# Probabilities scaled on GpSimd before they are turned, instead of outputs scaled after the product with V

## The chip, the cores and the metric

One core of a Trainium2 chip runs the whole program. The time is the device time of one execution in microseconds, as the median of several. Five engines work in parallel, each through its own queue in order: TensorE (PE, with PEld for its weight loads), VectorE (DVE), ScalarE (ACT), GpSimd (POOL) and SyncE (SP), which only issues DMAs. They meet through semaphores.

## The reference, cut to what matters

The program is one step of a two-layer backbone on 128 context tokens and 256 latent tokens: mixers (state-space heads and attention in layer 0, grouped-query attention in layer 1), each followed by a mixture of experts. The change lies in the attention of both layers:

```
def one_block(qi):
    s = jnp.einsum('bqgrd,bkgd->bgrqk', qi, k, preferred_element_type=jnp.float32) * scale
    p = jax.nn.softmax(s, axis=-1).astype(v.dtype)
    return jnp.einsum('bgrqk,bkgv->bqgrv', p, v)
```

Layer 0 has 8 heads with 96 features in queries and keys, layer 1 has 16 heads with 64; V has 64 in both. The 128 context tokens see only themselves. Each of the two blocks of 128 latent tokens sees 384 keys: 128 from a cache and 256 of its own. Everything is float32. Whether the inverse of a row's sum multiplies the probabilities or the finished output row makes no difference but for rounding.

## The kernel before, in words

The kernel places every instruction by hand; no scheduler reorders it. The work of an attention is cut into **units**: one head and one tile of 128 query tokens. `unit(u)` (L247) gives head and tile: six units in a row are a **pair** of heads, first both heads for tile 0 (128 keys), then both for tile 1, then both for tile 2 (384 keys each). Layer 0 has 24 units in 4 pairs, layer 1 has 48 in 8 pairs.

A unit goes through these steps. TensorE writes its scores with queries on the partitions into a bank of PSUM (L542). VectorE takes the negated maximum of each row (L1540). ScalarE takes the exponential into one of six buffers P and, in the same instruction, the row's sum, which a second record (ACTIVATION_READ_ACCUMULATOR) reads out (L1094); its semaphore is `e_ready`. TensorE turns the probabilities in blocks of 128x128 (L549), so that keys lie on the partitions, and ScalarE (L1102, even units) or VectorE (L1547, odd units) copies them to the buffer PT. When all six units of a pair are there, TensorE multiplies with V (L570, L573), both heads beside each other in one bank, with features on the partitions and query tokens along the row.

In that last layout the inverse sums lie the wrong way: they belong to tokens, which now run along the row. So VectorE inverts six sums at once (`inverse`, L1551), TensorE spreads each over 64 rows by a product of the broadcast column with the identity (L565, into bank 7), and VectorE copies the spread values to SBUF (L1555) and multiplies the outputs with them (L1556), which gives `o_ready`.

The order on TensorE is that of `attention` (L531): scores of units u and u+1, transposes of u-4 and u-3, and after the small transposes of the next pair the products of the pair before (`values`, L556). VectorE's queue has, for each such step, two maxima, the copy of a turned odd unit, and once per pair the reciprocal and the output. ScalarE's has two exponentials and the copy of a turned even unit. Five banks of PSUM (`RB`, L346) go round among scores and transposes in the order of the list `jobs`; a step takes a bank only when the engine that reads it has emptied it, five jobs before. A bank of scores counts as empty with `e_ready`. PT has one buffer for each head of a pair, so the copies of turned context units wait for the V products of the pair before (`pv_done`).

GpSimd does nothing during attention. Its queue issues the stores of states and caches ahead of it, and adds up squares for the next norm (L1952) behind it. SyncE streams the weights through a ring of eight slots that TensorE's progress releases (L434).

Of the kernel before, what the change touches and what calls it, by code (L numbers as in the profile page):

```python
# [22 lines left out]
P = 128  # L23
D = 1024
DC = D // P
T = 384
NT = T // P
# [49 lines left out]
def build(nc, small_d, x_d, w_d, y_d, stf_d, stb_d, ckv_d, kpe_d, gk_d, gv_d):  # L77
# [7 lines left out]
    with ctx:  # L85
# [22 lines left out]
        def region(base, *widths):  # L108
# [103 lines left out]
            dk_copied e_in e_mid dt_ready cum_copied e_cum xtok_ready xtok_used g_ready seg_ready dec_ready s_ready  # L212
            diag_done xw_ready st_done ysq_ready ynorm_ready ynormed cache_keys gsq_ready lsq_ready lr_ready latn_ready
            qt_copied qk_sq qk_r qk_ready qkT_ready max_ready e_ready inv_ready pt_act pt_dve pv_done o_ready x_new row_done
# [237 lines left out]
        def _(pe):  # L452
# [78 lines left out]
            def attention(kind, heads, q_of, k_of, v_of, places, Pb):  # L531

                PTb, _, rs = places[1:]
                base = 0 if kind == "mla" else NT * HM
                pairs = 0 if kind == "mla" else HM // 2
                for first in range(0, NT * heads + AHEAD, 2):
                    for u in (first, first + 1):
                        if u < NT * heads:
                            h, t = unit(u)
                            k0, nk = KEYS[t]  # L540
                            b = fill(kind, "s", u)
                            filled(mm(b[:, 0:nk], q_of(t, h), k_of(h, k0, nk), start=True, stop=True))  # L542
                    for v in (first - AHEAD, first - AHEAD + 1):
                        if v >= 0:
                            h, t = unit(v)
                            pe.wait_ge(S["e_ready"], base + v + 1)
                            b = fill(kind, "pT", v)
                            for k in range(KEYS[t][1] // P):
                                ins = pe.transpose(b[:, P * k:P * k + P], Pb[v % N_P][:, P * k:P * k + P], ident)  # L549
                            filled(ins)  # L550
                    done = first - AHEAD
                    if done > 0 and done % 6 == 0:
                        values(done // 6 - 1, pairs, v_of, PTb, rs)
                values(heads // 2 - 1, pairs, v_of, PTb, rs)

            def values(k, pairs, v_of, PTb, rs):  # L556
                pair = pairs + k
                rows = [slice(0, 64), slice(64, 128)]
                pe.wait_ge(S["inv_ready"], pair + 1)
                if pair:  # L560
                    pe.wait_ge(S["o_ready"], pair)
                for t in range(NT):
                    for i in range(2):
                        u = 6 * k + 2 * t + i
                        mm(ps[rows[i], 7, TILE[t]], rs[:, u:u + 1].broadcast_to([P, 64]), ident, start=True, stop=True)  # L565
# [440 lines left out]
        def _(act):  # L1006
# [267 lines left out]
            act.wait_ge(S["cum_copied"], 1)  # L1274
# [129 lines left out]
        def _(dve):  # L1404
# [125 lines left out]
            def attention(kind, heads, places, out):  # L1530
# [18 lines left out]
                def inverse(k):  # L1549
                    dve.wait_ge(S["e_ready"], base + 6 * k + 6)  # L1550
                    dve.reciprocal(rs[:, 6 * k:6 * k + 6], rs[:, 6 * k:6 * k + 6]).then_inc(S["inv_ready"], 1)  # L1551

                def pair_out(k):
                    dve.wait_ge(S["pv_done"], base // NT + 2 * k + 2)
                    link(dve.tensor_copy(out[:, k, :], ps[:, 7, 0:T]))  # L1555
                    tt(out[:, k, :], ps[:, 5 + (pairs + k) % 2, 0:T], out[:, k, :], MUL).then_inc(S["o_ready"], 1)  # L1556

                for u in range(0, n_u + AHEAD, 2):
# [5 lines left out]
                    if u and u % 6 == 0 and u <= n_u:  # L1564
                        inverse(u // 6 - 1)
# [231 lines left out]
            dve.sem_inc(S["cum_copied"], 1)  # L1797
# [146 lines left out]
        def _(pool):  # L1944
# [55 lines left out]

            sum_chunks(0, 0)
# [11 lines left out]
            pool.dma_start(ckv_d, latT[:, 2, 0:P]).then_inc(outs["ckv"], 16)  # L2013
            pool.wait_ge(S["row_cleared"], 16 * (NE * CAP // 512))
# [5 lines left out]
            pool.dma_start(gv_d, qkv3[:, 0, 1280:1536]).then_inc(outs["gv"], 16)  # L2020
            sum_chunks(1, 1)
# [100 lines left out]
```

## Time and profile before

| | us |
|---|---|
| median of 3 runs | 1020.64 (1020.46 to 1020.77) |
| the profiled execution | 1020.68 |
| its span | 1019.1 |
| PE busy | 877.8 (86%) |
| DVE busy | 346.8 (34%) |
| ACT busy | 276.2 (27%) |
| POOL busy | 85.4 (8%) |

The span is what the trace covers from the first to the last instruction; the profiled execution's own time is 1.6 us longer. A record of TensorE is one pass: a float32 product leaves two records, so 12 records of L565 are six products. Its ends are modelled and successive products overlap, so lengths of stretches are read from start to start. In a row of the timeline, the number in brackets is the idle time of the engine just before it, and the arrow names what ended it. The attention of layer 0 lies at 325.65 to 362.18 us, that of layer 1 at 705.60 to 773.43 us.

### The profile page before, as it was taken

The numbers are of one execution on the slowest core, as the hardware profiler recorded it, in microseconds if no ns is written. First come the engines' busy times: TensorE is split into PE (matmuls) and PEld (weight loads), VectorE is DVE, ScalarE is ACT, GpSimd is POOL, SyncE is SP. The second block draws the span as 40 slices with busy tenths as digits, with TensorE's granted clock in tenths as the row PEclk, the third lists the DMA queues.
The fourth block names the chain that finished last, engine by engine and source line by source line (L and its number), as shares of the span: only waits on it lengthen the run. The fifth ranks groups of instructions, "written<-read, shape, count | busy, mean of one in ns | idle before, by whom it ended". The sixth has DMA issues, their size and how long they took to land.

```text
span 1019.1 us, 13539 instructions
## 1 busy us (share of the span) xinstructions
PE 877.8 (86%) x5509; PEld 462.6 (45%) x5509; DVE 346.8 (34%) x829; ACT 276.2 (27%) x650; POOL 85.4 (8%) x96
## 2 busy tenths in 40 slices
PE   3899999696687989979999957997999979999982
PEld 0455656264343655554333315654555554332321
DVE  0423315565566520141021016464562150110113
ACT  2322414224254510142021014214551151210111
POOL 1400001020100001050000010000000140000002
PEclk9899999878998999969999987997999979999995
DMA  9999999955876012238999968024000327999925
GB/s 382 428 425 387 377 367 393 409 203 226 331 271 248 1 33 92 103 151 341 396 416 419 425 257 321 1 96 162 1 2 1 124 108 311 374 424 423 418 86 190
DMA packets 36049, 257.91 MB, mean 253 GB/s; under 512 B 3377, under 2 KB 3521, under 8 KB 21137
## 3 DMA queue, kind: packets, MB, share of 16 engines
q1 hardware_dynamic: 20160, 197.22, 48.0%
q0 software_dynamic: 12224, 47.01, 12.5%
q10 hardware_dynamic: 3600, 12.78, 3.1%
q8 instruction: 46, 0.75, 0.3%
q14 instruction: 19, 0.15, 0.0%
HBM read 235.68 MB, written 54.87 MB: 285 GB/s over the span
## 4 chain that ended last, share of the span: by engine, by line
PE 69%; DMA 11%; DVE 9%; ACT 4%; issue 3%; POOL 1%; SPq 1%; POOLq 0%; DVEq 0%; ACTq 0%
PE ps L528 22%; PE ps L738 8%; DMA U<-expert_rows 8%; PE ps L716 7%; PE ps L979 6%; PE ps L542 4%; PE ps L489 3%; PE ps L549 2%; PE ps L678 2%; DMA xT<-x_in 2%; PE ps L573 2%; PE ps L687 1%; PE ps L698 1%; DVE hT L1824 1%; PE ps L893 1%
## 5 line engine op out<-in xcount | busy, mean ns | idle before, releaser
L716 PE MATMUL ps<-ring,U 128*32 128x512 f32 x1072 | 152.7, 592 | 0.0
L528 PE MATMUL ps<-U,ring 128*128 128x384 f32 x320 | 106.4, 489 | 3.8 <-DVE U L1556 2.5
L738 PE MATMUL ps<-ring,U 128*32 128x512 f32 x672 | 85.7, 594 | 0.0
L528 PEld LDWEIGHTS ps<-U,ring 128*128 128x128 f32 x320 | 59.6, 189 | 48.0 <-issue 5.0
L716 PEld LDWEIGHTS ps<-ring,U 128*32 128x32 f32 x1072 | 44.7, 110 | 74.5 <-issue 73.0
L716 PE MATMUL ps<-U 128*32 128x512 f32 x168 | 73.1, 592 | 0.0
L716 PE MATMUL ps<-hT,U 128*32 128x512 f32 x168 | 73.1, 592 | 0.0
L489 PE MATMUL ps<-ring,cond_w 128*32 128x384 f32 x512 | 57.1, 578 | 16.2 <-DVE misc L1743 8.5
L979 PE MATMUL ps<-ring,hT 128*128 128x384 f32 x192 | 63.4, 488 | 0.8 <-issue 0.8
L528 PE MATMUL ps<-hT,ring 128*128 128x384 f32 x192 | 63.3, 488 | 0.9 <-issue 0.8
L1670 DVE TENSOR_TENSOR U<-ps,U 128x256 f32<-128x256 f32 x24 | 10.1, 422 | 125.3 <-ACT U L1157 125.3
L542 PE MATMUL ps<-U,hT 64*128 64x128 f32 (+3 forms) x144 | 46.2, 524 | 4.4 <-ACT U L1094 2.7
L528 PEld LDWEIGHTS ps<-hT,ring 128*128 128x128 f32 x192 | 36.1, 190 | 27.5 <-issue 3.3
L979 PEld LDWEIGHTS ps<-ring,hT 128*128 128x128 f32 x192 | 35.9, 190 | 26.4 <-issue 2.8
L1678 DVE COPY U<-ps 128x512 f32<-128x512 f32 x24 | 16.6, 691 | 87.5 <-PE ps L738 56.4
L1499 DVE SCALAR_TENSOR_TENSOR xT<-ps,misc,xT 128x128 f32<-128x128 f32 (+1 forms) x32 | 11.9, 413 | 97.9 <-PE ps L528 97.9
L1094 ACT ACTIVATE U<-ps,U 128x384 f32<-128x384 f32 (+1 forms) x72 | 36.5, 510 | 28.0 <-PE ps L549 13.4
L528 PE MATMUL ps<-ring,hT 128*128 128x384 f32 (+1 forms) x144 | 42.7, 452 | 0.5 <-issue 0.5
L1157 ACT ACTIVATE U<-ps 128x256 f32<-128x256 f32 x24 | 9.3, 386 | 121.2 <-PE ps L716 121.2
L738 PEld LDWEIGHTS ps<-ring,U 128*32 128x32 f32 x672 | 22.7, 110 | 37.9 <-issue 36.1
L1049 ACT ACTIVATE hT<-xT 128x384 f32<-128x384 f32 x24 | 11.7, 517 | 100.7 <-DVE xT L1499 90.0
L489 PEld LDWEIGHTS ps<-ring,cond_w 128*32 128x32 f32 x512 | 15.5, 124 | 48.8 <-issue 28.1
(305 smaller groups left out, 1271.0 us busy)
## 6 DMA issues: line engine op xcount, KB each, us to landing
ring<-w_in SPq DMA_DIRECT2D x102, 1536.0 KB, 10.9
expert_rows<-w_in POOLq DMA_DIRECT2D x16, 2048.0 KB, 88.1
expert_rows<-U ACTq DMA_DIRECT2D x24, 512.0 KB, 9.0
U<-expert_rows SPq DMA_DIRECT2D x22, 512.0 KB, 19.2
hT<-w_in SPq DMA_DIRECT2D x6, 1536.0 KB, 13.4
U<-w_in SPq DMA_DIRECT2D x6, 1536.0 KB, 16.7
small<-small_in SPq DMA_DIRECT2D x1, 3147.5 KB, 37.5
xT<-x_in SPq DMA_DIRECT2D x1, 1536.0 KB, 16.6
```

What stands on the lines that cost most here:

```text
L489: ins = mm(ps[q:q + 32, ADA_BANK[part], 0:384], cond_w[:, at:at + 32], w[:, k, :], start=(row == 0 and k < 4), stop=(last and k >= 4))
L528: ins = mm(out, lhs(k), rhs(k), start=(k == 0), stop=(k == n - 1))
L542: filled(mm(b[:, 0:nk], q_of(t, h), k_of(h, k0, nk), start=True, stop=True))
L549: ins = pe.transpose(b[:, P * k:P * k + P], Pb[v % N_P][:, P * k:P * k + P], ident)
L573: ins = mm(ps[rows[i], 5 + pair % 2, P:T], v_of(1 + c, 2 * k + i), pt[i][:, P + 256 * c:P + 256 * c + 256], start=(c == 0), stop=(c == NT ...
L678: ins = pe.transpose(ps[:, 3 + h, P * c:P * c + P], xgb[i % NR][:, 512 * h + P * c:512 * h + P * c + P], ident)
L716: ins = mm(ps[q:q + 32, r, :], xgT[:, r, P * k + q:P * k + q + 32], w[e][:, c:c + 512], start=(k == 0), stop=(k == DC - 1))
L738: ins = mm(ps[q:q + 32, 6 + h, :], actT_of[i % NR][:, P * j + q:P * j + q + 32], w[e][:, c:c + 512], start=(j == 0), stop=(j == 1))
L979: ins = mm(b[:, 0:384], hT[:, k, TILE[t]], w[:, k, :], start=(k == 0), stop=(k == DC - 1))
L1094: A(Pb[u % N_P][:, 0:nk], b[:, 0:nk], ACT.Exp, bias=nm[:, u:u + 1], accum_out=rs[:, u:u + 1]).then_inc(S["e_ready"], 1)
L1499: ins = stt(xT[:, c, SEG[s]], b[:, SEG[s]], gt[:, 2 * c + s:2 * c + s + 1], xT[:, c, SEG[s]], MUL, ADD)
L1678: dve.tensor_copy(ysb[i % 2][:, 512:1024], ps[:, 7, :]).then_inc(S["y_dve"], 1)
```

## The change

The rows of P are multiplied by their inverse sums before they are turned. VectorE inverts the sums of two units at a time, right after their exponentials (`inverse(u)`), GpSimd multiplies each P by its column in place and signals `p_scaled`, and the transposes wait for that instead of `e_ready`. The spreads through bank 7 and the product of the outputs with them are dropped; the output leaves PSUM by one copy. As the outputs alternate between two banks, the product with V now waits only for the output before the last. On GpSimd the multiplies stand behind the store of the compressed cache in layer 0 and behind the stores of keys and values in layer 1. One semaphore is merged into another elsewhere (`cum_copied` becomes the second step of `dt_ready`), with the same meaning.

```diff
@@ -530,7 +530,7 @@
 
             def attention(kind, heads, q_of, k_of, v_of, places, Pb):
 
-                PTb, _, rs = places[1:]
+                PTb = places[1]
                 base = 0 if kind == "mla" else NT * HM
                 pairs = 0 if kind == "mla" else HM // 2
                 for first in range(0, NT * heads + AHEAD, 2):
...
@@ -543,26 +543,21 @@
                     for v in (first - AHEAD, first - AHEAD + 1):
                         if v >= 0:
                             h, t = unit(v)
-                            pe.wait_ge(S["e_ready"], base + v + 1)
+                            pe.wait_ge(S["p_scaled"], base + v + 1)
                             b = fill(kind, "pT", v)
                             for k in range(KEYS[t][1] // P):
                                 ins = pe.transpose(b[:, P * k:P * k + P], Pb[v % N_P][:, P * k:P * k + P], ident)
                             filled(ins)
                     done = first - AHEAD
                     if done > 0 and done % 6 == 0:
-                        values(done // 6 - 1, pairs, v_of, PTb, rs)
-                values(heads // 2 - 1, pairs, v_of, PTb, rs)
-
-            def values(k, pairs, v_of, PTb, rs):
+                        values(done // 6 - 1, pairs, v_of, PTb)
+                values(heads // 2 - 1, pairs, v_of, PTb)
+
+            def values(k, pairs, v_of, PTb):
                 pair = pairs + k
                 rows = [slice(0, 64), slice(64, 128)]
-                pe.wait_ge(S["inv_ready"], pair + 1)
-                if pair:
-                    pe.wait_ge(S["o_ready"], pair)
-                for t in range(NT):
-                    for i in range(2):
-                        u = 6 * k + 2 * t + i
-                        mm(ps[rows[i], 7, TILE[t]], rs[:, u:u + 1].broadcast_to([P, 64]), ident, start=True, stop=True)
+                if pair > 1:
+                    pe.wait_ge(S["o_ready"], pair - 1)
                 pe.wait_ge(S["pt_act"], NT * (pair + 1))
                 pe.wait_ge(S["pt_dve"], NT * (pair + 1))
                 pt = [PTb[:, 896 * i:896 * i + 896] for i in range(2)]
...
@@ -1546,14 +1541,13 @@
                         dve.wait_ge(S["pv_done"], base // NT + h // 2 * 2)
                     dve.tensor_copy(*turned_piece(PTb, b, v)).then_inc(S["pt_dve"], 1)
 
-                def inverse(k):
-                    dve.wait_ge(S["e_ready"], base + 6 * k + 6)
-                    dve.reciprocal(rs[:, 6 * k:6 * k + 6], rs[:, 6 * k:6 * k + 6]).then_inc(S["inv_ready"], 1)
+                def inverse(u):
+                    dve.wait_ge(S["e_ready"], base + u + 2)
+                    dve.reciprocal(rs[:, u:u + 2], rs[:, u:u + 2]).then_inc(S["inv_ready"], 1)
 
                 def pair_out(k):
                     dve.wait_ge(S["pv_done"], base // NT + 2 * k + 2)
-                    link(dve.tensor_copy(out[:, k, :], ps[:, 7, 0:T]))
-                    tt(out[:, k, :], ps[:, 5 + (pairs + k) % 2, 0:T], out[:, k, :], MUL).then_inc(S["o_ready"], 1)
+                    dve.tensor_copy(out[:, k, :], ps[:, 5 + (pairs + k) % 2, 0:T]).then_inc(S["o_ready"], 1)
 
                 for u in range(0, n_u + AHEAD, 2):
                     if u < n_u:
...
@@ -1561,8 +1555,8 @@
                         largest(u + 1)
                     if u >= AHEAD:
                         turned(u - AHEAD + 1)
-                    if u and u % 6 == 0 and u <= n_u:
-                        inverse(u // 6 - 1)
+                    if u < n_u:
+                        inverse(u)
                     if u >= 12 and u % 6 == 0:
                         pair_out(u // 6 - 2)
                 for k in range((n_u + AHEAD - 2) // 6 - 1, heads // 2):
...
@@ -1998,6 +1992,15 @@
                         pool.indirect_dma_start(picked[t][c], None, rows_d,
                                                 bass.IndirectOffsetOnAxis(ap=row_of[:, NT * c + t:NT * c + t + 1], axis=0)).then_inc(y_picked[t][c], 16)
 
+            def attention(kind, heads, places, Pb):
+                rs = places[3]
+                base = 0 if kind == "mla" else NT * HM
+                for u in range(NT * heads):
+                    if u % 2 == 0:
+                        pool.wait_ge(S["inv_ready"], (base + u) // 2 + 1)
+                    p = Pb[u % N_P][:, 0:KEYS[unit(u)[1]][1]]
+                    pool.tensor_scalar(p, p, rs[:, u:u + 1], None, MUL).then_inc(S["p_scaled"], 1)
+
             sum_chunks(0, 0)
             clear_rows()
             pool.wait_ge(S["dk_copied"], 1)
...
@@ -2011,6 +2014,7 @@
             pool.dma_start(stb_d, h0[1]).then_inc(outs["stb"], 16)
             pool.wait_ge(S["latn_ready"], 1)
             pool.dma_start(ckv_d, latT[:, 2, 0:P]).then_inc(outs["ckv"], 16)
+            attention("mla", HM, m_att, mP)
             pool.wait_ge(S["row_cleared"], 16 * (NE * CAP // 512))
             sum_chunks(0, 1)
             normalise(0)
...
@@ -2018,6 +2022,7 @@
             pool.wait_ge(S["qk_ready"], N_PREP + 2 * NT)
             pool.dma_start(gk_d, qkv3[:, 0, 1024:1280]).then_inc(outs["gk"], 16)
             pool.dma_start(gv_d, qkv3[:, 0, 1280:1536]).then_inc(outs["gv"], 16)
+            attention("gqa", HQ, g_att, gP6)
             sum_chunks(1, 1)
             normalise(1)
             moe(1)
```

TensorE in layer 1, from score five of a pair to the end of the V products of the pair before it, before the change:

```order
L542 MATMUL ps<-U,hT 128x384 [waits pt_dve]
L542 MATMUL ps<-U,hT 128x384 [waits e_ready]
L549 MATMUL ps<-small,U 128x128 [waits e_ready]
L549 MATMUL ps<-small,U 128x128 [waits pt_act,e_ready]
L565 MATMUL ps<-small,U 64x128 [waits o_ready,inv_ready]
L565 MATMUL ps<-small,U 64x128 x5
L570 MATMUL ps<-U 64x128 [waits pt_dve,pt_act]
L570 MATMUL ps<-U 64x128
L573 MATMUL ps<-U,small 64x256 x2
L573 MATMUL ps<-U 64x256 x4
```

and now, at the same place:

```order
L542 MATMUL ps<-U,hT 128x384 [waits pt_dve]
L542 MATMUL ps<-U,hT 128x384 [waits e_ready]
L549 MATMUL ps<-small,U 128x128 [waits e_ready,p_scaled]
L549 MATMUL ps<-small,U 128x128 [waits pt_act,p_scaled]
L565 MATMUL ps<-U 64x128 [waits pt_dve,pt_act,o_ready]
L565 MATMUL ps<-U 64x128
L568 MATMUL ps<-U,small 64x256 x2
L568 MATMUL ps<-U 64x256 x4
```

These are scores five and six of a pair, the two small transposes of its first units, and the products of the pair before. The six spreads are gone (the lines that were L570 and L573 are now L565 and L568), and both transposes wait for `p_scaled`.

VectorE through one whole pair of layer 1, before (the maxima are L1540, the copies of turned units L1547):

```order
L1547 COPY U<-ps 128x128 [waits pv_done,job_done]
L1540 TENSOR_REDUCE U<-ps 128x1 [waits job_done] x2
L1547 COPY U<-ps 128x3x128 [waits job_done]
L1551 RECIPROCAL U<-U 128x6 [waits e_ready]
L1555 COPY U<-ps 128x384 [waits pv_done]
L1556 TENSOR_TENSOR U<-ps,U 128x384 [waits chain_dve]
L1540 TENSOR_REDUCE U<-ps 128x1 [waits job_done] x2
L1547 COPY U<-ps 128x3x128 [waits job_done]
L1540 TENSOR_REDUCE U<-ps 128x1 [waits job_done] x2
```

and now (maxima L1535, copies L1542, reciprocals L1546, output L1550):

```order
L1542 COPY U<-ps 128x128 [waits pv_done,job_done]
L1546 RECIPROCAL U<-U 128x2 [waits e_ready]
L1535 TENSOR_REDUCE U<-ps 128x1 [waits job_done] x2
L1542 COPY U<-ps 128x3x128 [waits job_done]
L1546 RECIPROCAL U<-U 128x2 [waits e_ready]
L1550 COPY U<-ps 128x384 [waits pv_done]
L1535 TENSOR_REDUCE U<-ps 128x1 [waits job_done] x2
L1542 COPY U<-ps 128x3x128 [waits job_done]
L1546 RECIPROCAL U<-U 128x2 [waits e_ready]
L1535 TENSOR_REDUCE U<-ps 128x1 [waits job_done] x2
```

The reciprocal stands in every step, behind the copy and ahead of the next maxima, and the product L1556 is gone.

## Rows read from the trace of the kernel before

**Rows 1.** The page's chain that ended last, by engine.

```profile
PE 69%; DMA 11%; DVE 9%; ACT 4%; issue 3%; POOL 1%; SPq 1%; POOLq 0%; DVEq 0%; ACTq 0%
```

**Rows 2.** Windows: stretch, busy time of engines, PEclk, DMA share, GB/s.

```profile
339.92:347.85 7.93, 7.54 (x56) 4.98 (x54) 4.87 (x12) 4.29 (x15) 0.00 (x0) 1.00 0.01 2
705.60:719.90 14.30, 14.27 (x69) 8.28 (x69) 6.57 (x16) 7.57 (x27) 0.00 (x0) 0.59 0.03 9
767.05:773.43 6.38, 3.92 (x43) 3.08 (x41) 3.58 (x9) 2.51 (x4) 0.00 (x0) 1.00 0.00 0
```

**Rows 3.** Timeline of TensorE, one pair of layer 1: start, length, line.

```profile
735.61 0.49 PE L542 MATMUL ps<-U,hT 64*128 64x128 f32 x4
...
737.86 0.88 PE L549 MATMUL ps<-small,U 128*128 128x128 f32 x6
738.66 0.91 PE L542 MATMUL ps<-U,hT 64*128 64x384 f32 x2
739.90 0.91 PE L542 MATMUL ps<-U,hT 64*128 64x384 f32 x2 [0.33 <-ACT U L1094]
740.74 0.48 PE L549 MATMUL ps<-small,U 128*128 128x128 f32 x2
741.15 0.88 PE L565 MATMUL ps<-small,U 128*64 128x128 f32 x12
741.85 0.39 PE L570 MATMUL ps<-U 128*64 128x128 f32 x4
...
743.47 0.49 PE L542 MATMUL ps<-U,hT 64*128 64x128 f32 x4
```

**Rows 4.** Timeline of VectorE, the same pair.

```profile
736.13 0.49 DVE L1540 TENSOR_REDUCE U<-ps 128x1 f32<-128x128 f32 x2
736.95 0.56 DVE L1547 COPY U<-ps 128x384 f32<-128x384 f32 x1 [0.32 <-PE ps L549]
737.42 0.18 DVE L1551 RECIPROCAL U<-U 128x6 f32<-128x6 f32 x1
737.52 0.52 DVE L1555 COPY U<-ps 128x384 f32<-128x384 f32 x1
738.07 0.56 DVE L1556 TENSOR_TENSOR U<-ps,U 128x384 f32<-128x384 f32 x1
738.54 1.01 DVE L1540 TENSOR_REDUCE U<-ps 128x1 f32<-128x384 f32 x2
```

**Rows 5.** Timeline of ScalarE, the same pair.

```profile
737.19 0.19 ACT L1094 ACTIVATION_READ_ACCUMULATOR U<-ps,U 128x1 f32 x1
...
739.17 0.58 ACT L1094 ACTIVATE U<-ps,U 128x384 f32<-128x384 f32 x1 [1.42 <-PE ps L549]
739.65 0.19 ACT L1094 ACTIVATION_READ_ACCUMULATOR U<-ps,U 128x1 f32 x1
739.74 0.57 ACT L1094 ACTIVATE U<-ps,U 128x384 f32<-128x384 f32 x1
```

**Rows 6.** GpSimd: timeline of a norm; group of one shape (busy, mean ns).

```profile
433.94 7.68 POOL L1957 TENSOR_TENSOR hT<-xT,U 128x384 f32<-128x384 f32 x8 [11.00 <-ACT U L1137]
...
L2008 POOL TENSOR_TENSOR hT<-hT 128x512 f32<-128x512 f32 x9 | 11.5, 1277 | 158.3 <-ACT hT L1303 158.3
```

**Rows 7.** Timeline, head of layer 1's sweep.

```profile
708.99 1.02 DVE L1540 TENSOR_REDUCE U<-ps 128x1 f32<-128x384 f32 x2 [0.26 <-PE ps L542]
709.40 0.20 ACT L1094 ACTIVATION_READ_ACCUMULATOR U<-ps,U 128x1 f32 x1
...
711.09 1.54 PE L549 MATMUL ps<-small,U 128*128 128x128 f32 x6
```

**Rows 8.** Timeline, end of layer 1's sweep.

```profile
769.79 0.88 PE L565 MATMUL ps<-small,U 128*64 128x128 f32 x12 [1.21 <-DVE U L1556]
770.47 0.42 PE L570 MATMUL ps<-U 128*64 128x128 f32 x4
...
772.22 0.56 DVE L1555 COPY U<-ps 128x384 f32<-128x384 f32 x1 [2.12 <-PE ps L573]
...
773.43 5.43 PE L528 MATMUL ps<-U,ring 128*128 128x384 f32 x16 [1.25 <-DVE U L1556]
```

More of the change, by code:

```diff
@@ L211, in build @@
             free_dve chain_dve chain_act sq_sum h_scaled xr_ready xr_used xc_raw xc_ready z_ready dk_by_feature
-            dk_copied e_in e_mid dt_ready cum_copied e_cum xtok_ready xtok_used g_ready seg_ready dec_ready s_ready
+            dk_copied e_in e_mid dt_ready e_cum xtok_ready xtok_used g_ready seg_ready dec_ready s_ready
             diag_done xw_ready st_done ysq_ready ynorm_ready ynormed cache_keys gsq_ready lsq_ready lr_ready latn_ready
-            qt_copied qk_sq qk_r qk_ready qkT_ready max_ready e_ready inv_ready pt_act pt_dve pv_done o_ready x_new row_done
+            qt_copied qk_sq qk_r qk_ready qkT_ready max_ready e_ready inv_ready p_scaled pt_act pt_dve pv_done o_ready x_new row_done
             row_copied qkv_ready rt_exp flags_ready chosen_ready rows_ready row_cleared scattered
@@ L1273, in _ @@
             gate_of(0, 0)
-            act.wait_ge(S["cum_copied"], 1)
+            act.wait_ge(S["dt_ready"], 2)
             A(e96[5], e96[4], ACT.Exp, scale=-1.0)
@@ L1796, in _ @@
             dve.wait_ge(S["free_dve"], emptied[index[("tot",)]][1])
-            dve.sem_inc(S["cum_copied"], 1)
+            dve.sem_inc(S["dt_ready"], 1)
             dve.wait_ge(S["e_cum"], 1)
```

## The prediction

> **What bounds the kernel now.** I read the page's chain first: TensorE holds 69% of the way to the end [rows 1]. Then I cut the two attention sweeps out of the span by windows. The twelve head pairs lie in 325.65 to 362.18 us (layer 0, four pairs) and 705.60 to 773.43 us (layer 1, eight pairs). Between them and after them the order of work is untouched, every DMA there is released by TensorE's own progress, and in the sweeps the DMA share is 0.00 to 0.03 in the stretches shown [rows 2]. So a sweep that ends earlier moves everything behind it by as much.
>
> A pair in the middle of layer 1 lasts 7.86 us (735.61 to 743.47) [rows 3], one of layer 0 7.93 us [rows 2]. The reader should see in it a TensorE that runs nearly without gaps: 7.54 us of 7.93 in layer 0. I count from the pair's start T = 735.61: transposes of the last two units of the old pair at T+2.25, score five at T+3.05, score six at T+4.29 after a gap of 0.33 that ScalarE ended, the two small transposes at T+5.13, the spreads at T+5.54, the products with V at T+6.24 [rows 3]. The gap matters as much as the spreads. Score six needs the bank that the exponential of the third unit empties. That exponential starts at T+3.56 [rows 5], because VectorE begins its maximum only at T+2.93, behind reciprocal, copy and product (T+1.81 to T+2.93) [rows 4]. So two things set a pair's length: TensorE's own work, and VectorE's stretch ahead of that maximum.
>
> **What goes.** The spreads: six products per pair (12 records), 741.15 to 741.85, that is 0.70 us of TensorE per pair [rows 3]. On VectorE a pair's output was a copy and a product, 0.55 and 0.47 us from start to start [rows 4]; now one copy remains, which I take at 0.47 like the product, since nothing waits on it inside the engine.
>
> **What comes.** Three reciprocals of two columns for one of six. One issues in 0.10 us (737.42 to 737.52) [rows 4], and its length is a fixed cost at that size. Each waits for the second exponential of its own two units, where the old one waited for sums long done; behind it in VectorE's queue stand the copy of the output and the next two maxima, for which ScalarE waits. And 72 GpSimd multiplies, two per step, ahead of the transposes.
>
> Worked through one pair of layer 1. The reciprocal for units five and six of the old pair now stands ahead of the first maximum, which moves from T+0.52 to T+0.62 [rows 4]. The exponential of unit two gives its sum at T+1.77 now (737.19 plus 0.19) [rows 5], 0.10 later T+1.87, and with 0.04 to pass it on the reciprocal starts at T+1.91 instead of T+1.81. Copy at T+2.01, third maximum at T+2.48: 0.45 earlier than T+2.93. The exponential follows, T+3.11, its sum 0.67 later at T+3.78, score six at T+3.84. Its predecessor, at T+3.05, takes 0.51, so a gap of 0.28 stays but the start is 0.45 earlier than T+4.29. The two small transposes and the V products follow with the same lengths, without the spreads. The pair is shorter by 0.45 + 0.70 = **1.15 us**: 6.71 for 7.86.
>
> Is VectorE's later queue a new bound? The reciprocal for units three and four waits until T+4.39 (third exponential T+3.11, fourth 0.57 later, sum 0.67 after that, 0.04). The fifth maximum starts at T+4.49 instead of T+4.33, its exponential near T+5.14, the sixth's sum is there at T+6.4. The next pair needs it only at its own first transposes, after T+6.71. Covered, by some 0.5 us.
>
> **GpSimd's price.** No multiply of one tensor by a column runs there in this trace. The nearest row is its product of 128x384 tiles, eight in 7.68 us, 0.96 each; the same engine takes 1.28 for 128x512 [rows 6], the upper end; VectorE passes over such a tile in 0.50 (two maxima in 1.01) [rows 4], the lower end. I take 0.96, the row of the same engine and tile. The small tiles I take at 0.4. A pair is then 4 x 0.96 + 2 x 0.4 = 4.6 us of GpSimd in 6.71: it isn't full. The tightest delivery is the sixth unit's. VectorE's copy of a turned tile must wait for the V products to free the target, so the reciprocal behind it starts at T+0.52 and ends at T+0.70; GpSimd starts at T+0.78 (0.08 to pass it on) and ends the second tile at T+2.70, TensorE sees it at T+2.76, and the transpose was due at about T+2.65. Those 0.1 us are swallowed by the gap ahead of score six. At 0.50 there is no wait at all. At 1.28 that transpose starts at T+3.40, score five 0.5 later, score six at T+4.41, and as it starts without a gap it takes 0.51, not 0.84: the small transposes come at T+4.92 instead of T+4.68, 0.24 us per pair.
>
> The Trainium skill speaks here, in "GPSIMD Engine Reference", section 4.1: elementwise work with two inputs is about twice VectorE's time there, with one input it runs roughly at line rate. The first half agrees with 0.96 against 0.50 [rows 4, 6]. By the second half one multiply would be an estimated 0.45 us, and the whole would end near 1008.7; no row here shows it.
>
> **Ends of a sweep.** Head of layer 1: TensorE runs at half clock there (PEclk 0.59 over the head) [rows 2]. The fifth and sixth maxima start from 708.99, close behind two others; now the second reciprocal stands between, and waits for the fourth sum, which is there at 709.60 [rows 7] and comes 0.08 later behind the first reciprocal. Fifth maximum 709.84 instead of 708.99, its exponential 0.63 later at 710.47, the next 0.57 after it, the sixth's sum at 711.71, so the transposes of units three and four start at 711.77 instead of 711.09 [rows 7]: +0.68. The first V product then lacks its spreads, -0.70. Together 0.0. Head of layer 0: the scores over 96 rows are slower there and hide the same wait, so only -0.70 is left. Ahead of layer 1's multiplies GpSimd's queue has the DMA issues of two caches, over before the first score, and behind them the sums of the next norm, which wait for the projection; neither meets them.
>
> Tail: today the last spreads wait for the output product of the pair before (1.21 us idle) [rows 8]; that wait goes, but GpSimd's is late next. The last transpose starts at T+2.76 of the tail (T = 767.05), its copy 0.6 later takes 0.55, the V products start at T+3.97, VectorE's copy 1.75 later (770.47 to 772.22), the projection 0.62 after that, at T+6.34. It starts at T+6.38 today (773.43) [rows 8]. So -0.05 each; at 0.50 per multiply -0.95 each, at 1.28 +0.6 each.
>
> **The sum.** Eight whole pairs (two in layer 0, six in layer 1, each between two of the same kind) x 1.15 = 9.2; heads 0.7; tails 0.1: 10.0 us. The pairs in layer 0 I take like those of layer 1. The profiled execution took 1020.68 (span 1019.1, 1.6 outside), within 0.04 of the median 1020.64. So 1020.64 - 10.0 = **1010.6 us**. With multiplies at 0.50: 1008.8. At 1.28: 10.0 - 1.3 - 8 x 0.24 = 6.8, 1013.8.
>
> **Rivals.**
> VectorE takes back what its shorter output gives: if the reciprocals' waits cost the 0.45 again, through latencies that no row shows, only the spreads go: 12 x 0.70 less 0.68 in the head, 7.7 us, 1012.9. For it: each reciprocal waits on an engine that waits on VectorE. Against it: the 0.28 gap and the 0.5 us of cover above.
>
> The clock: most of layer 1's head runs at half clock, and the new waits there add gaps. If full clock comes one pair later, that pair's 6.1 us of TensorE work grows by 1.54/0.88 (six transposes at either clock) [rows 3, 7], some 4 us: 1014.6. Against it: today's tails have gaps of 1.2 us and still show 1.00 [rows 2, 8].
>
> Slower than before: GpSimd holds up the sixth unit's transpose. That starts at T+0.84+2a for a multiply of a us; scores five and six take 1.52 from it with the pick-up and the small transposes and V products 2.03 more, so the pair lasts 4.39+2a once that is over 6.71. With the tails, each 2a longer than their 4.42, and 0.7 from the heads, the whole breaks even at a = 1.6 us. At a = 2.0 a pair lasts 8.39: 8 x 0.53 + 2 x 2.04 - 0.7 = 7.6 slower, 1028. At twice 1.28 for both sizes GpSimd needs 4 x 2.5 + 2 x 0.8 = 11.6 us per pair and the time is near 1056. For it: a form of instruction not in the trace. Against it: one input less than the row of 0.96, and a rate that it must miss by two thirds.
>
> No change: none of it reaches the end because the experts' phase waits for rows by DMA. Against it: those DMAs are issued behind stores that TensorE's progress releases. 1020.6.
>
> **Chances.** Forecast (multiply 0.5 to 1.3 us, VectorE covered) 0.62; VectorE takes it back 0.16; clock 0.08; slower through GpSimd 0.08; no change 0.06. A measurement of this kernel can tell 0.2%, about 2 us, from nothing. Faster 0.86, within 0.2% 0.06, slower 0.08. The range runs from 1006.5 (multiply at the lower end, 1008.8, and the gap of 0.28 gone in eight pairs too) to 1016.5 (the clock case, and half of what a multiply of 1.28 costs), which leaves out GpSimd as a bound and no change.
>
> **What would show it.** Whole pairs of 6.7 us, no gap ahead of the V products, TensorE waiting for ScalarE ahead of score six by 0.3. GpSimd's multiply under 1.0 us. TensorE's transposes waiting for GpSimd only in the tails, near 1 us each. Wrong it would be if transposes wait for GpSimd in every pair, or if the maxima start later behind the reciprocals than reckoned.

## The result and the profile after

The changed kernel takes 1015.57 us (8 executions, 1014.02 to 1019.17) against 1020.70 before (8, 1019.44 to 1025.28) in the same rounds: a ratio of 0.9951, 95% interval 0.9932 to 0.9970, so 5 us faster. A second comparison with 12 executions gave 1016.50 for 1021.54, 0.9945 (0.9924 to 0.9967). The forecast was 1010.6, with a range of 1006.5 to 1016.5: the first median lies 0.9 us inside its upper end. The second comparison gives nearly the first number, so I take the gain as 5 to 5.5 us: half of the 10.0 that the sum had.

One whole pair of layer 1 in the changed kernel, on its four engines together; the columns are those of the timeline of [rows 3], and POOL is GpSimd:

```profile
743.97 0.49 PE L542 MATMUL ps<-U,hT 64*128 64x128 f32 x4
744.18 0.29 DVE L1542 COPY U<-ps 128x128 f32<-128x128 f32 x1 [1.19 <-PE ps L568]
744.39 0.15 DVE L1546 RECIPROCAL U<-U 128x2 f32<-128x2 f32 x1
744.64 3.62 POOL L2002 TENSOR_SCALAR U<-U 128x384 f32<-128x384 f32 x4 [0.32 <-DVE U L1546]
...
746.30 1.01 DVE L1535 TENSOR_REDUCE U<-ps 128x1 f32<-128x384 f32 x2
746.93 0.58 ACT L1089 ACTIVATE U<-ps,U 128x384 f32<-128x384 f32 x1 [0.89 <-PE ps L549]
747.15 0.55 PE L549 MATMUL ps<-small,U 128*128 128x128 f32 x3 [0.39 <-POOL U L2002]
747.63 0.94 PE L542 MATMUL ps<-U,hT 64*128 64x384 f32 x4
748.50 0.48 PE L549 MATMUL ps<-small,U 128*128 128x128 f32 x2
748.91 0.44 PE L565 MATMUL ps<-U 128*64 128x128 f32 x4
```

The pair starts at T = 743.97 and the next at 750.57: 6.60 us for 7.86 [rows 3]. The third maximum starts at T+2.33 (746.30), where it started at T+2.93 [rows 4]. The wait for ScalarE ahead of score six is gone: scores five and six run as one stretch from 747.63. In its place TensorE waits 0.39 us for GpSimd, at the sixth unit's transpose (747.15, T+3.18). What stands between the V products (L568) and that transpose is a chain: the small copy at 744.18, the reciprocal behind it at 744.39, two multiplies from 744.64. It is the chain of work that ended last in every whole pair, not only in this one (start, length, what):

```profile
744.18 0.29 DVE U L1542
744.47 0.08 DVE U L1546
744.55 0.08 issue
744.64 2.48 POOL U L2002 x2
747.11 0.04 issue
747.15 0.55 PE ps L549 x3
747.70 0.86 PE ps L542 x4
748.57 0.41 PE ps L549 x2
748.98 0.37 PE ps L565 x4
749.35 1.34 PE ps L568 x12
```

With 0.09 us from the end of the V products to the next small copy this makes 6.61 us, the whole length of the pair, and 2.48 of it are GpSimd's. In layer 0 the same loop makes 6.85: the multiplies again take 2.47, the scores 1.29 in place of 0.86 and the small transposes 0.22 in place of 0.41.

What a multiply costs, from the groups by shape (busy time, mean ns of one; idle before):

```profile
L2002 POOL TENSOR_SCALAR U<-U 128x384 f32<-128x384 f32 x48 | 59.1, 1243 | 9.5 <-DVE U L1546 9.5
L2002 POOL TENSOR_SCALAR U<-U 128x128 f32<-128x128 f32 x24 | 14.2, 603 | 48.3 <-DVE U L1546 48.3
```

1.24 us for 384 columns and 0.60 for 128, where [rows 6] gave 0.96 for the product of two tensors of 384 columns. Two in a row take 2.46, 1.23 each.

The end of layer 1's sweep, which answers to [rows 8]:

```profile
763.79 0.95 PE L549 MATMUL ps<-small,U 128*128 128x128 f32 x6
764.46 2.46 POOL L2002 TENSOR_SCALAR U<-U 128x384 f32<-128x384 f32 x2 [0.32 <-DVE U L1546]
765.75 0.55 PE L549 MATMUL ps<-small,U 128*128 128x128 f32 x3 [1.01 <-POOL U L2002]
766.98 0.55 PE L549 MATMUL ps<-small,U 128*128 128x128 f32 x3 [0.67 <-POOL U L2002]
768.26 0.69 PE L565 MATMUL ps<-U 128*64 128x128 f32 x4 [0.74 <-DVE U L1542]
768.72 1.09 PE L568 MATMUL ps<-U,small 128*64 128x256 f32 x4
769.57 1.75 PE L568 MATMUL ps<-U 128*64 128x256 f32 x8
771.99 0.59 PE L528 MATMUL ps<-U,ring 128*128 128x384 f32 x1 [0.68 <-DVE U L1550]
```

and the windows of that pair and that tail (columns as in [rows 2]):

```profile
743.97:750.57 6.60, 6.21 (x44) 3.61 (x42) 4.46 (x13) 4.28 (x15) 6.08 (x7) 1.00 0.00 0
763.79:771.99 8.20, 5.09 (x30) 3.03 (x28) 2.55 (x7) 2.50 (x4) 2.81 (x3) 0.79 0.00 0
```

Three waits of 1.01, 0.67 and 0.74 us stand in the tail. Behind the third the eight last records of the V products take 1.75 us, where eight in a whole pair took 1.03: the granted clock is 0.79 over the tail, as it falls to 0.50 at about 767.6, just behind the last transposes. It lasts 8.20 us for 6.38.

**Where the time is.** I cut each trace at the first score of a sweep, at the start of each pair, and at the first product of the projection behind it. In us:

| | head, layer 0 | pairs, layer 0 | tail, layer 0 | head, layer 1 | pairs, layer 1 | tail, layer 1 | both sweeps |
|---|---|---|---|---|---|---|---|
| before | 14.27 | 7.93 | 6.39 | 14.30 | 7.86 | 6.38 | 104.36 |
| before, second trace | 14.33 | 7.93 | 6.39 | 13.50 | 7.86 | 6.38 | 103.60 |
| changed | 14.05 | 6.85 | 6.88 | 13.69 | 6.61 | 8.20 | 96.17 |
| changed, second | 15.44 | 6.85 | 8.38 | 12.61 | 6.61 | 8.38 | 98.17 |
| changed, third | 15.42 | 6.85 | 8.39 | 13.68 | 6.61 | 8.39 | 99.24 |

Pairs repeat to 0.02 us. Heads and tails don't. From the mean of two to the mean of three the sweeps get 6.1 us shorter, and the first trace alone, at 8.2, was a lucky one inside the sweeps. Outside them the program is the same, and its executions scatter by as much as the change is worth: ahead of layer 0's sweep 325.65 and 328.51 us in the two traces of before, 326.6 to 328.2 in the three of the changed kernel; between the sweeps 343.42 and 343.43 against 347.63, 343.02 and 345.25. The profiled executions of before took 1020.68 and 1025.29 us, those of the changed kernel 1019.17 (the slowest of its eight), 1019.16 and 1021.54. Their means differ by 3.0 us, while their sweeps differ by 6.1: outside the sweeps the three of the changed kernel spent 922.1 us and the two of before 919.0.

### The profile page after: what moved, and what is told of

Read it like the earlier page. It is cut to its first block, busy times and chain, and to the rows that moved or that the text cites. A ratio compares the mean times of both kernels' runs of the same rounds, so it can differ in the third digit from the quotient of the medians.

```text
span 1017.6 us, 13324 instructions
## 1 busy us (share of the span) xinstructions
PE 874.0 (86%) x5365; PEld 459.3 (45%) x5365; DVE 343.1 (34%) x841; ACT 276.3 (27%) x650; POOL 158.5 (16%) x168
## 4 chain that ended last, share of the span: by engine, by line
PE 67%; DMA 11%; DVE 9%; POOL 4%; ACT 4%; issue 3%; SPq 1%; DVEq 0%; POOLq 0%; ACTq 0%
PE ps L528 22%; PE ps L733 8%; DMA U<-expert_rows 8%; PE ps L711 7%; PE ps L974 6%; PE ps L489 3%; POOL U L2002 3%; PE ps L673 2%; PE ps L542 2%; PE ps L568 2%; DMA xT<-x_in 2%; PE ps L682 2%; PE ps L693 1%; DVE hT L1818 1%; PE ps L888 1%
## 5 line engine op out<-in xcount | busy, mean ns | idle before, releaser
L2002 POOL TENSOR_SCALAR U<-U 128x384 f32<-128x384 f32 (+1 forms) x72 | 73.0, 1030 | 57.9 <-DVE U L1546 57.9
L1992 POOL DMA_INDIRECT U<-expert_rows,U x12 | 11.4, 949 | 311.1 <-issue 311.1
L542 PE MATMUL ps<-U,hT 64*128 64x128 f32 (+3 forms) x144 | 40.5, 512 | 2.2 <-ACT U L1346 0.9
```

The costliest lines, as they stand in the source:

```text
L2002: pool.tensor_scalar(p, p, rs[:, u:u + 1], None, MUL).then_inc(S["p_scaled"], 1)
```

## The experiments

### Does something outside the sweeps take the gain back?

Four kernels ran together: the changed one again, the one before again, and two in which only one layer's attention has the new form. Their edit, in short (the same test picks the old or the new lines on TensorE and VectorE; GpSimd's multiplies are left out in the old layer):

```diff
+        NEW = ("mla",)      # or ("gqa",)
-                            pe.wait_ge(S["p_scaled"], base + v + 1)
+                            if kind in NEW:
+                                pe.wait_ge(S["p_scaled"], N_SC[kind] + v + 1)
+                            else:
+                                pe.wait_ge(S["e_ready"], base + v + 1)
```

The changed kernel again:

> The changed kernel once more, for a second trace. The first trace gives the two sweeps together 8.2 us less than before (layer 0 34.6 for 36.5, layer 1 61.5 for 67.8), while the medians differ by 5.1 us; it shows 2.5 us more ahead of layer 0's sweep and 4.2 us more between the sweeps. Theory A (those extra times belong to single executions: TensorE's clock at other moments and DMA waits of other lengths): the second trace shows the sweeps within 0.5 us of the first, but other amounts outside them, and the median stays 4 to 7 us under before. Theory B (the change itself makes the phase between the sweeps longer): the stretch between the sweeps is again 3 to 5 us longer than before's 343.4.

The kernel before again:

> The kernel before once more, one look for a second trace. Theory A: its sweeps again take 36.5 and 67.8 us within 0.5, but the stretches outside move by 2 us or more against its first trace (325.7 us ahead of layer 0's sweep, 343.4 between, 245.7 behind). Theory B: the stretches outside repeat within 1 us.

Layer 0 alone:

> Only layer 0's attention has the new form. By the first trace its sweep gains 1.9 us (two pairs at 6.85 for 7.93, head 0.2, tail 0.5 lost). Theory A: the median is 1 to 3 us under before. Theory B (the experts of layer 0 wait for DMAs and take it back): no change, within 1 us, or slower by up to 2.

Layer 1 alone:

> Only layer 1's attention has the new form. By the first trace its sweep gains 6.3 us (six pairs at 6.61 for 7.86, head 0.6, tail 1.8 lost, 1.3 of it at half clock). Theory A: the median is 5 to 7.5 us under before. Theory B: as layer 0 is left as it was, nothing is given back there, 6 to 7 us, so more than the whole change gives.

Measured: the changed kernel 0.9945 (0.9924 to 0.9967); layer 0 alone 1.0001 (0.9980 to 1.0022), 1022.13 us; layer 1 alone 0.9937 (0.9908 to 0.9967), 1015.84 us. Layer 1 alone gives all of the gain that can be told from noise; layer 0's part is nothing, within 2 us either way.

The stretch between the sweeps was 343.02 in the second trace of the changed kernel, 343.79 in layer 0 alone, and 347.00 in layer 1 alone, whose layer 0 is the old one. So Theory B's 3 to 5 us, there each time, fall, and its figure for layer 1 alone (more than the whole change gives) isn't seen either; its figure for layer 0 alone, no change, is. Less than that isn't excluded: over all traces of this document that stretch has a mean of 345.4 us in the thirteen with the new form in layer 0 (343.0 to 347.6) and 344.0 in the four with the old form (342.0 to 347.0). Theory A missed in two places. Layer 0 alone is not 1 to 3 us faster, and the sweeps don't repeat within 0.5 us: layer 0's new sweep took 34.63, 37.53 and, alone, 37.53 us, for 36.53 and 36.59 of before. Its two pairs gain 2.2 us; in all but the first trace its head and tail lose these and 1 us more, at half clock. The second trace of before behaves as Theory A has it outside the sweeps: 2.9 us more ahead of them and 2.5 more behind.

### What holds a pair at 6.6 us?

The reciprocal for units five and six stood behind a copy that waits for the V products. Here it stands ahead:

```diff
+                    if u < n_u and u % 6 == 4:
+                        inverse(u)
                     if u >= AHEAD:
                         turned(u - AHEAD + 1)
-                    if u < n_u:
+                    if u < n_u and u % 6 != 4:
                         inverse(u)
```

> In the changed kernel, VectorE's reciprocal for units five and six of a pair stands ahead of the copy of the turned small tile, not behind it, so it needn't wait for the V products of the pair before. Theory A (a pair's last wait is TensorE's for GpSimd at the sixth unit's transpose, 0.40 us, because that reciprocal is late): the wait goes, whole pairs fall from 6.61 to 6.2 to 6.4 us in layer 1 and from 6.85 to 6.6 in layer 0, the tails shorten by about 0.5, the median lies 2 to 4 us under the changed kernel's. Theory B (VectorE's queue of waiting reciprocals is the bound): pairs stay at 6.6, as the maxima behind it start no earlier.

Measured: 1012.80 us, 0.9922 (0.9893 to 0.9950) against before; pairs 6.61 in layer 1 as they were, 6.69 for 6.85 in layer 0, tails 6.52 and 6.54. TensorE's wait at the sixth unit's transpose is gone, as Theory A had it, and yet the pair in layer 1 is no shorter, as Theory B had it. One turn of the chain of work that ended last shows why (start, length, what):

```profile
739.32 0.55 PE ps L549 x3
739.86 0.72 PE ps L542 x2
740.58 0.10 ACT U L1089
740.67 0.02 issue
740.70 0.18 DVE U L1546
740.88 0.08 issue
740.96 4.92 POOL U L2004 x4
```

The old loop is broken, but another through GpSimd is just as long. It has four multiplies, 4.92 us, and then TensorE, ScalarE and VectorE for the other 1.7: together 6.61 again. GpSimd is busy with its six multiplies for 6.07 us of a pair and waits 0.54 for a reciprocal. So Theory B's length is right and its cause, VectorE's queue, is not what the chain shows. The next experiment has the early reciprocal too and takes a multiply per pair from GpSimd (whose loop leaves the sixth unit out):

```diff
                     dve.reciprocal(rs[:, u:u + 2], rs[:, u:u + 2]).then_inc(S["inv_ready"], 1)
+                    if u % 6 == 4:
+                        dve.wait_ge(S["inv_ready"], (base + u) // 2 + 1)
+                        p = Pb[(u + 1) % N_P][:, 0:384]
+                        ts(p, p, rs[:, u + 1:u + 2], None, MUL).then_inc(S["max_ready"], 1)
```

> As early_inverse, and VectorE multiplies the sixth unit of every pair itself, so GpSimd has three multiplies of 128x384 and two of 128x128 per pair. Theory E (early_inverse's pairs still take 6.61 us because GpSimd is full: 4 x 1.23 + 2 x 0.6 = 6.1 plus one wait of 0.5): pairs fall to 6.1 to 6.3 in layer 1 and to about 6.5 in layer 0, where TensorE is next; tails about 5.5. Theory F (VectorE's and ScalarE's loop of waits sets 6.6): pairs stay at 6.6 or grow by 0.3 to 0.5, since VectorE gets 0.5 us of work more.

Measured: 1014.53 us, 0.9938 (0.9915 to 0.9961); pairs 6.68 to 6.75 in layer 1, 6.69 in layer 0, tails 5.72 in both. Theory E's length falls; the pair grew by 0.07 to 0.14, which is near Theory F's lower end. GpSimd now idles for 3.4 us of 13 in layer 1, and it is off the chain: in layer 1's pairs the chain that ended last consists of TensorE's records alone. In them the load of score six's weights still waits for an exponential:

```profile
741.55 0.29 PEld L542 LDWEIGHTS ps<-U,hT 64*128 64x128 f32 x2 [0.28 <-ACT U L1092]
```

That is the wait of 0.28 us, and nearly the pair of 6.71, that the prediction had for a multiply of 0.96. So three limits lie within 0.15 us of each other: two loops through GpSimd, each at 6.61, and TensorE's own work with that wait. What the third would be without VectorE's additional multiply (0.77 us) is not shown.

Now the two parts of the gain, each by itself. First the spreads back on TensorE:

```diff
+                for t in range(NT):
+                    for i in range(2):
+                        mm(ps[rows[i], 7, TILE[t]], ident[:, 0:1].broadcast_to([P, 64]), ident, start=True, stop=True)
                 pe.wait_ge(S["pt_act"], NT * (pair + 1))
```

> The changed kernel with its twelve times six spreads back on TensorE, from a column of the identity and read by nobody; VectorE's shorter output and GpSimd's multiplies stay. As the prediction has it (0.70 of a pair is TensorE's, 0.45 or more VectorE's): whole pairs of 7.3 us in layer 1, 6.61 plus 0.70. Rival (TensorE has spare time in a pair, which the spreads only fill): pairs of 6.6 to 6.9, and what the change gives comes from VectorE's side.

Measured: pairs of 7.27 us in layer 1 and 7.51 in layer 0, that is 0.66 more in both (1024.81 us, one execution). In the old kernel, VectorE's output cut to a copy:

```diff
-                    link(dve.tensor_copy(out[:, k, :], ps[:, 7, 0:T]))
-                    tt(out[:, k, :], ps[:, 5 + (pairs + k) % 2, 0:T], out[:, k, :], MUL).then_inc(S["o_ready"], 1)
+                    dve.tensor_copy(out[:, k, :], ps[:, 5 + (pairs + k) % 2, 0:T]).then_inc(S["o_ready"], 1)
```

> The kernel before with VectorE's output cut to one copy from PSUM (the outputs then lack their inverse sums; the spreads stay on TensorE). It isolates VectorE's share of a pair. As the prediction has it: third maximum 0.45 to 0.55 us earlier, whole pairs of 7.3 to 7.45 us for 7.86 in layer 1. Rival (the gap ahead of score six costs nothing, TensorE's work is the length): pairs of 7.8.

Measured: 1015.22 us in one execution; pairs of 7.27 us (0.59 less than 7.86), tails of 5.20 and 5.19 for 6.39 and 6.38, both sweeps 96.5 us. In layer 1, 0.59 and 0.66 make the 1.25 that the change gives a pair. VectorE's half is larger than 0.45 because TensorE no longer pauses ahead of score six (the load of its weights still waits for ScalarE, 0.35 us where it was 0.94):

```profile
743.52 1.55 PE L542 MATMUL ps<-U,hT 64*128 64x384 f32 x4
```

1.55 us from five's start to six's end, where the old trace has 0.91 starting at 738.66 and 0.91 at 739.90 [rows 3]: 2.15. That the halves add up is partly chance. The two kernels between old and new are held by different chains, no_product by TensorE's work and spreads_kept by the loop through GpSimd, and in layer 0 they do not meet: 7.34 and 7.51 us, so that 0.59 and 0.66 stand against a whole of 1.08 there. The one instruction of VectorE was worth as much, over both sweeps with their tails, as the whole change in its best trace (96.2).

### The slower rival's price

```diff
-                    pool.tensor_scalar(p, p, rs[:, u:u + 1], None, MUL).then_inc(S["p_scaled"], 1)
+                    pool.tensor_scalar(p, p, ones[:, 0:1], None, MUL).then_inc(S["p_scaled"], 1)
+                    pool.wait_ge(S["p_scaled"], 2 * (base + u) + 1)
+                    pool.tensor_scalar(p, p, rs[:, u:u + 1], None, MUL).then_inc(S["p_scaled"], 1)
```

> The changed kernel with every GpSimd multiply doubled (first by a column of ones), so that a multiply costs about 2.5 us for 128x384 and 1.2 for 128x128, with a wait between the two. This is the slower rival's price, tried. As the prediction has it, GpSimd then bounds the pair: 4 x 2.5 + 2 x 1.2 = 12.4 us or a little more per pair in both layers, tails longer by 2.5 us, the whole some 60 us over the changed kernel's. If GpSimd weren't on the path before, at 1.2 us, pairs would stretch by less than that sum says.

Measured: 1094.94 us in one execution, 79 over the changed kernel's median where some 60 were expected; pairs of 12.7 to 13.7 us, tails of 12.0 and 12.2, and heads 6 to 7 us longer, which the expectation had left out. GpSimd is busy 24.88 of 26 us:

```profile
740.00:766.00 26.00, 15.78 (x71) 7.97 (x71) 8.89 (x26) 9.30 (x33) 24.88 (x25) 0.70 0.00 1
```

So GpSimd bounds the kernel here, as the slower rival said. Most pairs take what the multiplies cost, 4 x 2.47 + 2 x 1.2 = 12.3 us, and the hand-overs between them. One point doesn't show how the time grows between 1.23 and twice that; but at 1.23 the chain above already has two multiplies in each pair.

### What lengthens the tails?

One kernel fills TensorE's waits there with products nobody reads:

```diff
+                            if v >= NT * heads - 2:
+                                for _ in range(2):
+                                    mm(ps[:, 7, 0:384], ident, hTt[:, 0:384], start=True, stop=True)
                             pe.wait_ge(S["p_scaled"], base + v + 1)
...
+                for _ in range(2):
+                    mm(ps[:, 7, 0:384], ident, hTt[:, 0:384], start=True, stop=True)
                 values(heads // 2 - 1, pairs, v_of, PTb)
```

> The changed kernel with six products nobody reads (identity by 128x384, into the bank that is free now), two ahead of each of the last two transposes of a sweep and two ahead of its last V products, where TensorE idles for 1.0, 0.7 and 0.7 us. Theory C: PEclk stays at 1.00 and both tails take 6.9 to 7.6 us, though there is more work. Theory D: one tail or both at 0.7 to 0.8, 8.2 us or more.

The other has the early reciprocal and lets VectorE multiply the last two units of each sweep:

```diff
+                        link(dve.reciprocal(rs[:, u:u + 2], rs[:, u:u + 2]))
+                        for v in (u, u + 1):
+                            p = Pb[v % N_P][:, 0:384]
+                            ts(p, p, rs[:, v:v + 1], None, MUL).then_inc(S["max_ready"], 1)
```

> The same, and the last two units of each sweep are multiplied by VectorE, right behind their reciprocal, so TensorE waits for GpSimd in no tail. Theory C (TensorE's clock falls in the tails because of the three waits there): tails of 4.7 to 5.5 us instead of 6.9 to 8.4, PEclk 1.00 in both, and the median 4 to 6 us under the changed kernel's. Theory D (the clock falls at such places whatever the waits): tails shorter by the waits only, at PEclk 0.7 to 0.8 in at least one.

And the repeats, with a third trace of the changed kernel:

> The changed kernel a third time, one look for its heads and tails. Theory C (the three waits in each tail let TensorE's clock fall, in some executions): a tail takes either 6.9 us (PEclk 1.00) or 8.2 to 8.4 (0.7 to 0.8), each layer by itself; the pairs repeat at 6.85 and 6.61 within 0.02.

> fill_tail once more, for its two tails. Theory C (TensorE's clock falls in a tail because of the three waits there): again PEclk 1.00 and 7.8 us in both. Theory D (it falls at such places whatever the waits, in seven of ten tails so far of the changed form): most likely one tail or both at 9 us or more.

> fill_tail a third time, the same expectations: Theory C 7.8 us in both tails, Theory D one or both at 9 us or more.

> early_and_tail once more, for its tails and its head in layer 0. Theory C: 5.0 us in both tails at PEclk 1.00. Head of layer 0: 14.1 us if the half-clock stretch begins with the sweep, as in its first trace; about 15.4 if it began ahead of the sweep and comes back inside the head, as in three traces with the changed form.

| | tails, us | PEclk under 1.00 |
|---|---|---|
| changed form, waits of 1.0, 0.7 and 0.7 us: 8 tails in 5 traces | 6.86 and 6.88 in two, 8.20 to 8.39 in six | six |
| the same with spreads in place of the third wait: 2 tails of spreads_kept | 6.87, 8.37 | one |
| early reciprocal, waits of 0.7, 0.7 and 0.7: 2 tails of early_inverse | 6.52, 6.54 | none |
| waits filled: 6 tails in 3 traces | 7.79 to 7.84 | none |
| waits ahead of the last transposes removed, one of 1.0 left: 4 tails in 2 traces | 5.01, 5.02 | none |
| old form: 6 tails in 4 traces | 6.37 to 6.39 | none |

(The eight are three traces of the changed kernel and one tail each of the two kernels with one new layer.) One of the slow six beside one with its waits filled, in windows (columns as above):

```profile
760.17:768.55 8.38, 5.30 (x30) 3.06 (x29) 2.55 (x7) 2.50 (x4) 2.81 (x3) 0.72 0.00 0
```

```profile
765.40:773.23 7.83, 7.14 (x43) 4.31 (x41) 2.56 (x7) 2.50 (x4) 2.80 (x3) 1.00 0.00 0
```

The first is the changed kernel's second trace, the second fill_tail's first: 1.8 us more work for TensorE, 0.55 us less time (7.8 us, though, where 6.9 to 7.6 were expected). Theory C holds and Theory D falls: with the waits filled or the two ahead of the last transposes gone, the clock stayed at its upper level (2.4 GHz) in ten tails of ten; with them it went to the lower level (1.2 GHz) in seven of ten, at some point from the last transposes to the first V product, and the V products ran at half clock. Two waits were enough in one of the seven. How much waiting it takes is open: the 2.1 us of early_inverse did nothing in two tails, which at odds of seven in ten can be chance, and the old tails had two waits of 1.2 us, with a full stretch of products between, and it never fell. The `early_and_tail` kernel ran 1009.59 us in 6 executions, 0.9894 (0.9865 to 0.9923) against before: the fastest here, 11 us under the kernel before and some 6 under the changed one, with which it did not run side by side. The one execution of its repeat took 1014.25.

## Why the prediction missed

By its own steps, with a mean over the four traces that hold each layer's new form (the three of the changed kernel and the half) against the three that hold its old form:

- **GpSimd's price** was mis-sized: 0.96 taken, 1.23 measured, near the upper end of 1.28. By it the prediction had the sixth unit's transpose covered, and named as a sign of being wrong that transposes wait for GpSimd in every pair. They do, by 0.39 us in layer 1 and 0.20 in layer 0, and the loop through two multiplies is the length of every pair. So the step that had GpSimd with room to spare failed: it is busy 6.08 us of 6.60, and what bounds a pair is the loop through it that the prediction gave to the slower rival.
- **The pairs** were predicted to give 9.2 us and gave 6 x 1.25 + 2 x 1.08 = 9.7. That this is close is partly luck. For a multiply of 1.23 the prediction's own 4.39+2a has pairs of 6.85 us, a gain of 1.01 each; layer 1 took 6.61, since the transpose came at T+3.18, not at T+0.84+2a = T+3.30, and the rest of the pair took 3.42, not 3.55. Layer 0's 6.85 meets the formula by chance: its scores are slower. The chain to the third maximum came out near T+2.48: T+2.33. The split was 0.45 for VectorE and 0.70 for TensorE, measured 0.59 and 0.66 in layer 1.
- **The tails** are the step that cost the forecast. Predicted 0.05 us shorter each; measured 1.6 us longer each on the mean (8.01 and 7.96 for 6.39 and 6.38). The formula 4.42+2a gives 6.88 with the measured multiply, and 6.86 to 6.88 is what tails took that kept their clock. So 0.5 us of each is the term's size, and the rest is the fall of TensorE's clock, 1.5 us in most of the slow tails. The prediction had the waits ("near 1 us each") and the clock as a rival, but put it in the head of layer 1 alone, at 0.08, and argued against it with the old tails, whose gaps are longer but fewer.
- **The head of layer 0** was to give 0.70 and lost 0.8 on the mean: 14.05 in one trace, 15.4 in three, against 14.3. The undisturbed 14.05 gives only 0.27, so the new waits are not all hidden as the prediction had it: TensorE waits for GpSimd in that head too (0.23 us). In the three the clock's lower level came once 7 us ahead of the sweep and once more inside it, at the slow steps; in the others once, from 1 us ahead of the first scores. The six traces of the other kernels with the new form there and the same head (fill_tail's three, early_inverse, early_and_tail's two) had 14.05 to 14.07, and over all ten the mean is 14.5, longer than the old one by 0.2. The earlier fall comes while the changed part has yet to run, so it belongs to the scatter; whether the old form would then have fallen a second time too, no run here settles.
- **The head of layer 1** was to stay even, and did within its scatter (13.5 for 13.3, single traces from 12.1 to 14.3).

Together: 9.7 - 3.2 - 0.8 - 0.2 = 5.5 us, with a measured gain of 5.1 and 5.0. That these agree is not a proof that the account is complete. The traced executions themselves differ by only 3.0 us, the other 3 us being scatter, or something else, outside the sweeps, and with the ten heads in place of the four the sum would be 6.1.

The rival that VectorE takes its gain back fell (the third maximum is 0.60 earlier), and so did no change. The slower rival's loop is real and is the one that bounds a pair; its break-even of 1.6 us was not reached, so it didn't make the kernel slower. The range's upper end lies 0.3 us above its own terms (1014.6 + 1.6 = 1016.2); nothing turns on that.

The rule weighed in the prediction, from "GPSIMD Engine Reference", section 4.1 of the Trainium skill, has elementwise work with one input at roughly line rate on GpSimd. The trace disagrees: the multiply by a column takes 1.24 us for 384 columns, more than the two-input products of the same tile at 0.86 to 1.00, and more than twice the 0.55 of VectorE for the same multiply. The measurement decides.

## What to carry to other kernels

Removing work from the bounding engine and putting a step on an idle one paid here in the steady state, but an engine that was idle can come onto the chain at once: follow the chain in the new trace before you believe that the step is covered. At the end of the loop nothing covers it, so work the tail out with every instance of the new step at its full cost, and let a nearer engine do the last pieces. Short waits on TensorE close together can cost more than their length, because the products behind them may run at half clock: look at the granted clock of each new stretch of waits. And before moving work off an engine, try what one instruction fewer on the engine that others wait for would give: here VectorE's one product was half of each pair's gain in layer 1.

## What the runs showed of the hardware that I had not expected

- GpSimd's multiply of a float32 tile by a per-partition column takes 1.24 us for 128x384 and 0.60 for 128x128: 2.5 ns per column on top of 0.28. Its two-input products take 0.86 to 1.00 for 384 columns, by group, and 1.27 for 512. One input less is not faster.
- VectorE does that multiply from SBUF to SBUF in about 0.55 us per 384 columns where two stand in a row (1.09 us, early_and_tail); a single one in the share kernel took 0.77.
- TensorE's granted clock fell behind two or three waits of 0.7 to 1.1 us, close together, in seven tails of ten. It never fell in the ten tails where they were filled or only one of 1.0 us was left, in the six old ones, where two of 1.2 us stand apart, or in two with three waits of 0.7. The same tail took 6.9 or 8.4 us.
